# The second product of a split score matmul over 128 rows in place of 64

**Profiler page.** The page is one execution under the profiler, slowest core; times in us unless marked ns, Lnnn a source line. Parts: engine busy times, 40 slices in busy tenths (PEclk is TensorE's granted clock), DMA queues, the critical chain, the costliest instruction groups (busy, mean ns, idle before and its releaser), DMA issues.

```text
span 791.1 us, 9920 instructions; the slowest of 8 cores (781.3 to 791.1 us)
## 1 busy us (share of the span) xinstructions
PE 684.5 (87%) x3421; PEld 513.2 (65%) x3421; DVE 543.4 (69%) x1021; ACT 408.0 (52%) x673; POOL 29.7 (4%) x22
## 2 busy tenths in 40 slices
PE   0488776788998999999999998999979898987985
PEld 0367665666776777777888886787545455565664
DVE  2687566585755655445676458663997779899996
ACT  3773343623334234443214858353866676697771
POOL 0000002410000000000000221000000000000000
PEclk9998887897999999999999999999989999999898
DMA  8995534101011011011014536527783779999950
GB/s 244 337 327 179 149 143 159 54 0 54 1 54 53 2 53 54 1 54 54 7 48 156 218 136 226 202 97 269 246 307 111 292 256 341 343 349 321 325 205 13
DMA packets 22993, 127.40 MB, mean 161 GB/s; under 512 B 2944, under 2 KB 3200, under 8 KB 11424
## 3 DMA queue, kind: packets, MB, share of 16 engines
q1 hardware_dynamic: 19120, 115.56, 42.3%
q10 hardware_dynamic: 3536, 10.94, 4.4%
q0 software_dynamic: 288, 0.28, 0.1%
HBM read 123.36 MB, written 2.36 MB: 159 GB/s over the span
## 4 chain that ended last, share of the span: by engine, by line
PE 50%; DVE 28%; issue 8%; ACT 8%; DMA 4%; ACTq 1%; SPq 0%; DVEq 0%
PE pj L1160 30%; DVE w_lo L888 7%; DVE a_lo L888 6%; PE po L1409 5%; DMA arena<-in_ada_t 3%; PE pt L1364 2%; PE sc L1248 2%; DVE arena L1822 2%; ACT w_hi L1455 1%; PE sc L1227 1%; PE pt L1313 1%; DVE arena L1995 1%; PE sc L1247 1%; PE sc L1257 1%; PE sc L1333 1%
## 5 line engine op out<-in xcount | busy, mean ns | idle before, releaser
L1160 PE MATMUL pj<-w_hi,a_hi 128*128 128x512 f32 (+2 forms) x492 | 207.6, 422 | 14.0 <-DVE w_lo L888 7.3
L1160 PE MATMUL pj<-w_hi,a_lo 128*128 128x512 f32 (+2 forms) x492 | 196.7, 400 | 0.0
L1160 PE MATMUL pj<-w_lo,a_hi 128*128 128x512 f32 (+2 forms) x492 | 196.1, 399 | 0.0
L888 DVE TENSOR_TENSOR w_lo<-raw,w_hi 128x1024 fp32r<-128x1024 f32 x88 | 104.6, 1226 | 35.1 <-ACT w_hi L1455 34.1
L1160 PEld LDWEIGHTS pj<-w_hi,a_hi 128*128 128x128 f32 (+1 forms) x492 | 93.3, 190 | 35.8 <-DVE w_lo L888 9.7
L1455 ACT ACTIVATE w_hi<-raw 128x1024 fp32r<-128x1024 f32 x88 | 89.9, 1052 | 37.7 <-DMA raw<-in_weights 16.0
L1160 PEld LDWEIGHTS pj<-w_hi,a_lo 128*128 128x128 f32 (+1 forms) x492 | 92.8, 189 | 25.0 <-issue 1.2
L1160 PEld LDWEIGHTS pj<-w_lo,a_hi 128*128 128x128 f32 (+1 forms) x492 | 93.6, 190 | 18.3 <-issue 0.8
L1509 ACT ACTIVATE arena<-sc,nmax 128x512 f32<-128x512 f32 (+5 forms) x76 | 40.6, 537 | 104.3 <-DVE nmax L2012 53.6
L2012 DVE TENSOR_REDUCE nmax<-sc 128x1 f32<-128x512 f32 (+5 forms) x76 | 36.1, 504 | 48.7 <-PE sc L1257 44.5
L888 DVE TENSOR_TENSOR a_lo<-arena,a_hi 128x1024 fp32r<-128x1024 f32 x56 | 65.9, 1220 | 0.6 <-ACT a_hi L1455 0.2
(11 more groups left out here) (281 smaller groups left out, 988.9 us busy)
## 6 DMA issues: line engine op xcount, KB each, us to landing
raw<-in_weights SPq DMA_DIRECT2D x52, 1024.0 KB, 5.8
arena<-in_weights SPq DMA_DIRECT2D x45, 1024.0 KB, 8.9
arena<-in_ada_t SPq DMA_DIRECT2D x12, 1024.0 KB, 21.4
arena<-in_x ACTq DMA_DIRECT2D x4, 512.0 KB, 13.3
arena<-in_x ACTq DMA_DIRECT2D x1, 2048.0 KB, 11.3
x_rows<-arena ACTq DMA_DIRECT2D x4, 512.0 KB, 3.9
arena<-in_mem ACTq DMA_DIRECT2D x1, 1024.0 KB, 10.0
arena<-in_b_gate ACTq DMA_DIRECT2D x6, 136.0 KB
```

What stands on the lines that cost most here:

```text
L888: return V.tensor_tensor(lo[:, z].rearrange("p k n -> p (k n)"), raw_ring[pl.raw_slot[u]][:, half], hi[:, z].rearrange("p k n -> p (k n)") ...
L1160: mm = pe.matmul(dst, st[x], mv[y], start=b["first"] and i == 0 and z == 0, stop=b["last"] and i == last and z == 2)
```

**Timings so far.**

| what | before |
| --- | --- |
| median of 3 runs | 792.49 us (791.94 to 794.87) |
| profiled execution, slowest core (its span) | 791.1 us |
| spans of the 8 cores in it | 781.3 to 791.1 us |
| TensorE matmul busy | 684.5 us, 87% |
| VectorE busy | 543.4 us, 69% |
| ScalarE busy | 408.0 us, 52% |
| share of TensorE matmuls in the chain that ended last | 50% |

**Computes.**

```python
def block(bi):
    ...
    s = jnp.einsum('bghqd,bgqnkd->bghqnk', qb, kg).reshape(B, G, hpg, NSA_QBLK, topk * SLC_BLOCK)
    ...
    p_slc = masked_softmax(s, m.reshape(B, G, 1, NSA_QBLK, topk * SLC_BLOCK))
    ...
    s = jnp.einsum('bghqd,bgkd->bghqk', qb, kwb)
    p_win = masked_softmax(s, mw)
```

**Modification.** The second matmul reads all 128 rows of `q_pair[:, h]`, which is the stationary operand of the first matmul, and all 128 rows of `k_lo`, in place of the 64 rows of one half. The product of the low queries and the low keys is thereby added to the scores. The number of instructions, the columns and the bytes moved stay.

```diff
                                 w, blk = max(n, 2 * P), 2 * s["br"] + h // 4
-                                other = slice(DH - p.start, 2 * DH - p.start)
                                 pe.matmul(dst[:, o:o + w], q_pair[:, h, qs], k_hi[:, blk, 0:w], start=True, stop=False)
-                                pe.matmul(dst[:, o:o + w], q_pair[other, h, qs], k_lo[other, blk, 0:w], start=False,
-                                          stop=False)
+                                pe.matmul(dst[:, o:o + w], q_pair[:, h, qs], k_lo[:, blk, 0:w], start=False, stop=False)
```

**Estimate beforehand.** The prediction took TensorE, through the distance between matmuls, to bound the kernel where the change acts: 18.6 us from 64 triples, less 3 us for waits, 15.5 us gained, 792.5 - 15.5 = 777 us, range 771 to 784.

**Effect.** Run time went down by 1.4%.

The changed kernel takes 780.88 us (779.59 to 782.92, 4 runs), against 792.22 us for the kernel before on the same chip: a ratio of 0.9858 with a 95% interval of 0.9825 to 0.9892. That is 11.3 us less, with 8.6 to 13.9 us inside the interval.

A forecast was written before the change was run, and what follows sets the result against it.

The forecast's parts named there:

- its terms, 18.6 and 3 us: Stage of triples: 18.6 us less from hidden loads in 64 triples, minus an estimated 3 us lost to longer waits.
- The cause of the gain: TensorE loads: one changing from 128 rows to 64, or back, begins only when the running matmul is done.
- The size of it in a triple: Second product and mask product: 0.19 + 0.10 = 0.29 us less per triple, 18.6 us over 64, whatever the columns.
- the 11.0 us of idle time before the mask product's load: Mask product's load after the 64-row product: its 11.0 us idle time was read as a load exposed by the row change.
- the 3 us taken off: Stage of triples: estimated loss as shorter steps lengthen TensorE's waits for turned probabilities; 15.5 us gain expected.
- the splits alone: VectorE in the stage: splits of weights hold it where TensorE's waits lengthen; part of the 3 us estimate.
- the way to no gain: Idle time belongs to repeating the operand and accumulating in one bank, and 64 more rows lower the clock: 792 to 794 us.
- The rest of the kernel shifts: Stages after the triples: should only shift, since their transfers start when buffers come free.
- TensorE sets the pace: From 280 to 320 us: TensorE's matmuls busy 39.52 of 40 us at full clock, VectorE 20.11, ScalarE 16.77.
- 8.5 us of waits: Stage of triples before the change: TensorE already waits 8.5 us for ScalarE to move turned probabilities.

**Why the prediction was right in its mechanism and too large in its gain.**

The prediction was faster, 777 us, 15.5 us less than before (its terms, 18.6 and 3 us, give 15.6). The kernel became faster, by 11.3 us, to 780.88 us. The main cause: with all matmuls of a triple over 128 rows, the loads of their stationary operands pass under the matmuls before them, and each of 64 triples takes 0.28 us less.

**The cause of the gain, right.** I said that a load of a stationary operand which changes the number of rows from 128 to 64, or back, can't slip under the running matmul. Three measurements show it. With the change, the idle time ahead of the second product's load fell from 15.8 to 1.8 us over the stage, and the product from 0.31 to 0.12 us with 256 columns. With 128 rows but the stationary operand of another head, the kernel took 778.66 us (ratio 0.9833), so the repeated operand does nothing. With both products over 64 rows it took 791.37 us (ratio 0.9988), and the 0.31 us stood at the first product and 0.12 at the second: the exposed load sits wherever the row count changes. The Trainium skill states this in TensorEngine Tiling (Array Packing), Key Properties: "Changing tiling mode (not just tile) drains the TensorE". The traces agree, and show the price as 0.19 us into 64 rows and 0.09 out of them. Another sentence of the Trainium skill, in TensorE: Matmul & The Clock Gate, The mechanism, has loads overlap with matmuls in flight only where the row groups differ; the section's text ahead of it also allows this for a load into the background weight buffer. Taken alone, the first sentence isn't what these traces show: a load of 128 rows takes 0.19 us, and yet such products over the same 128 rows start 0.12 us apart.

**The size of it in a triple, right within 4%.** I took 0.19 + 0.10 = 0.29 us for each of 64 triples, 18.6 us. The chain after shows 0.19 + 0.09 = 0.28 us, 17.9 us in all, and 0.19 to 0.20 us at the second product with 384 and 512 columns too. One reading behind it was too broad: I took the 11.0 us of idle time before the mask product's load for a sign of exposed loads, and with every load hidden 8.3 us of it are still there.

**What is kept of it, wrong: the 3 us taken off were too few.** Between two cores with the same clock in the stage (0.96), one of the kernel before and one with 128 rows and another head's stationary operand, the stage fell from 181.8 to 170.3 us, by 11.5 of the 17.9 us. So 6.4 us were not kept, where I had taken off 3 as an estimate. The listed waits of TensorE grew by 4.3 us of that, from 9.9 to 14.2. These are the lines of the kernel before, on core 0; with 128 rows they read 12.6 and 1.6 us:

```profile
PE po L1409 <- ACT arena L1599: 8.6, 6, 1.9
PE po L1398 <- DVE arena L2206: 1.3, 1, 1.3
```

Most of the other 2.1 us are waits too short to count as idle time. Ten times in the stage with 128 rows a product with the values starts 0.20 to 0.37 us behind the mask product, with no idle time listed, and once before; elsewhere it is 0.07 us. That is 1.5 us more. This is one of them, on core 1 of the changed kernel (L1597 writes turned probabilities, L1255 is the mask product, L1407 the product with the values):

```profile
287.45 0.60 ACT L1597 ACTIVATE arena<-pt 128x512 f32<-128x512 f32 x1
...
287.97 0.23 PE L1255 MATMUL sc<-maskb,idb 128*128 128x128 bf16 x1
...
288.19 0.85 PE L1407 MATMUL po<-arena 128*128 128x64 f32 x6
```

The product with the values starts 0.22 us behind the mask product, as the turned probabilities are written until 288.05; a like place before shows 0.07 us (305.44 to 305.51). The limit is the time from scores to turned probabilities, through the row maximum on VectorE, the exponential and the copy on ScalarE, with splits of weights (1.2 us each), rotations and reductions (1.2 us each) ahead of them in VectorE's order. I had named the splits alone. With those splits shortened to 128 of 1024 columns in both kernels, the change took 13.3 us off the stage at equal clock, and the waits grew by 2.9, so the splits account for some 2 of the 6.4 us. With the second product left out altogether, 10.4 us less for TensorE made the stage only 5.0 us shorter. So each microsecond taken from TensorE's stream here is worth about 0.64 us at first (11.5 of 17.9) and 0.5 next.

**The clock, a term that the prediction didn't have.** I named a lower clock only in the way to no gain. The granted clock of the stage was 0.96 or 0.95 on all cores before, 0.94 on cores 0 to 3 and 0.90 or 0.91 on cores 4 to 7 after. Between 0.96 and 0.94 lie 2.8 us (170.3 and 173.1 us, both with 128 rows), so of the 11.5 us some 8.5 were left on those cores. Against cores at 0.95 before (183.8 us) it is 10.5 us. The timed gain of 11.3 us has an interval from 8.6 to 13.9, so it can't tell these figures apart. Half of the extra time at the lower level, 1.2 GHz, lengthened a stretch that the kernel before has too, 240 to 250 us into the span. The other half is a new stretch, and it came behind a wait that the change had lengthened: ahead of one product with the values TensorE stood 0.62 us before and 1.45 us after. These are the 4 us around that wait, before, and with 128 rows on a core that stayed at 2.4 GHz there; then, on a core that fell, the 4 us around the same wait and the 4 us behind it:

```profile
218.00:222.00 4.00, 3.38 (x19) 2.31 (x17) 2.64 (x7) 1.38 (x3) 0.00 (x0) 1.00 0.00 0
```

```profile
218.00:222.00 4.00, 2.55 (x21) 2.20 (x20) 1.87 (x6) 1.47 (x4) 0.00 (x0) 1.00 0.02 4
```

```profile
214.00:218.00 4.00, 2.66 (x17) 2.06 (x15) 3.12 (x9) 1.42 (x4) 0.00 (x0) 1.00 0.00 0
218.00:222.00 4.00, 3.89 (x17) 3.46 (x18) 0.96 (x5) 1.62 (x5) 0.00 (x0) 0.62 0.00 0
```

The same wait is there with and without the fall, and with both products over 64 rows three cores were at 0.94 though no wait had grown. So the cause of the fall isn't settled. With the splits of weights shortened the clock was 0.97 or 0.98 on both sides of the change.

**The rest of the kernel shifts, right.** Behind the stage core 0 takes 438.0 us before and 437.8 after. The busy shares and the full clock of one 40 us stretch, on which I rested "TensorE sets the pace", came from a good stretch: over the whole stage TensorE stood 10.4 of 181.8 us already (181.80 - 171.44), and I had counted 8.5 us of waits.

**What to carry to other kernels.**

Keep the number of rows of neighbouring matmuls the same, even at the price of multiplying rows that add nothing needed: in this kernel a product of 64 rows between two of 128 costs 0.19 us at its load and 0.09 us at the next one, and as many columns at 128 rows take no longer. A 64-row matmul next to another of 64 rows costs nothing extra (0.12 us with 256 columns). Before counting such a gain in full, compare the time between two steps with the latency of the chain that runs beside them: where TensorE already waits for it a few times, a part of the gain turns into waiting. Here about six tenths were kept, one case and not a rule. Compare stages at equal granted clock, as a step of the clock from 0.96 to 0.94 is worth a quarter of this gain.

**What the runs showed of the hardware.**

The granted clock has a third value in these records besides 1.00 and 0.50. On cores 4 to 7 of the changed kernel it stood at 0.81 us by us from 155 to 181 us and again from 193 to 207, while cores 0 to 3 read 1.00 or 0.50 from 155 to 181. These are 155 to 182 us on core 0 and on core 4:

```profile
155.00:182.00 27.00, 21.68 (x127) 17.86 (x127) 21.65 (x54) 7.74 (x18) 0.00 (x0) 1.00 0.11 39
```

```profile
155.00:182.00 27.00, 23.41 (x117) 19.39 (x115) 21.58 (x50) 7.04 (x17) 0.24 (x1) 0.81 0.00 1
```

Core 4 does 117 matmuls in the time in which core 0 does 127, and its die's stages are 1.8 to 3.3 us longer than the other's (175.2 to 176.5 against 173.2 to 173.4 us). The Trainium skill, in TensorE: Matmul & The Clock Gate, Seeing it yourself, describes a peak-current limiter that takes a whole die to 13/16 of the clock; 13/16 is 0.81, and the trace agrees in the value. That it stayed on one die in the profiled execution agrees too. Here it came and went within the stage: from 209 us on core 4 is back at 1.00, with all eight cores at work.

The load of 64 rows takes 183 ns and that of 128 rows 192 ns before the change (64 of each), so halving the rows of a load saves almost nothing by itself.
